# A causal convolution moved from VectorE to GpSimd, in three chunks among the level differences

### What is the reference?

```python
def rglru_group(u_in, gate_in, conv_w, conv_b, w_r, b_r, w_i, b_i, lam, gain):
    b, t, _ = u_in.shape
    u = (causal_dwconv(u_in, conv_w) + conv_b.astype(u_in.dtype)).astype(jnp.float32)
    uh = u.reshape(b, t, RG_HEADS, HEAD_DIM)
    r = jax.nn.sigmoid(jnp.einsum('btnd,nde->btne', uh, w_r.astype(jnp.float32))
                       + b_r.astype(jnp.float32)).reshape(b, t, RG_WIDTH)
    ig = jax.nn.sigmoid(jnp.einsum('btnd,nde->btne', uh, w_i.astype(jnp.float32))
                        + b_i.astype(jnp.float32)).reshape(b, t, RG_WIDTH)
    log_a = -RG_C * r * jax.nn.softplus(-lam.astype(jnp.float32))
    a = jnp.exp(log_a)
    beta = jnp.sqrt(-jnp.expm1(2.0 * log_a))
    _, h = lax.associative_scan(_linear_combine, (a, beta * ig * u), axis=1)
    return head_rmsnorm(h * jax.nn.gelu(gate_in.astype(jnp.float32)), gain)

# in hgrn2_group, for each chunk of tokens
    diff = G[:, :, :, None, :] - G[:, :, None, :, :]
    decay = jnp.where(mask, jnp.exp(jnp.minimum(diff, 0.0)), 0.0)
    scores = jnp.einsum('bhtk,bhsk,bhtsk->bhts', qc, kc, decay)
```

### What does the change do?

The convolution leaves VectorE's program. GpSimd makes it, chunk 0 ahead of the wait for the running sums, chunk 1 ahead of the differences of level 3, chunk 2 ahead of those of level 4. A tap takes two dependent instructions there (multiply into a spare chunk of `z`, then add) where VectorE had one, so a chunk is seven instructions, each waiting for the one before. TensorE waits for GpSimd's mark instead of VectorE's.

```diff
+def conv_pool(k, e, out, src, taps, bias, tmp):
+    e.tensor_scalar(out, src, taps[-1], bias, MUL, ADD).then_inc(*k.POOL())
+    for d in range(1, len(taps)):
+        e.wait_ge(*k.pool())
+        e.tensor_scalar(tmp[:, d:T], src[:, 0:T - d], taps[-1 - d], None, MUL).then_inc(*k.POOL())
+        e.wait_ge(*k.pool())
+        e.tensor_tensor(out[:, d:T], out[:, d:T], tmp[:, d:T], ADD).then_inc(*k.POOL())
+
+
+def rg_conv_pool(k, e, c):
+
+    t, V = k.t, k.V
+    if c == 0:
+        e.wait_ge(*k.act("z", 4))
+        e.wait_ge(*k.dve("hg", "in"))
+    cw = V["rg_conv_w_2"]
+    conv_pool(k, e, t["u"][:, c, :], t["z"][:, c, :], [cw[:, j * 3 + c:j * 3 + c + 1] for j in range(4)], V["rg_conv_b_2"][:, c:c + 1], t["z"][:, 12, :])
+    if c == 2:
+        k.mark("pool_done", "rg", "u")
...
 def decay_less_pool(k, e, nm, n):
 
+    rg_conv_pool(k, e, 0)
     e.wait_ge(*k.dve(nm, "sums"))
     for li in range(1, 9):
+        if li in (3, 4):
+            rg_conv_pool(k, e, li - 2)
         h = LEVELS[li]
...
     if li == 3:
         e.wait_ge(*k.total("rg_in"))
-        e.wait_ge(*k.dve("rg", "u"))
+        e.wait_ge(*k.pool("rg", "u"))
...
-    if li == 1:
-        e.wait_ge(*k.act("z", 4))
-        cw = V["rg_conv_w_2"]
-        for c in range(3):
-            conv_dve(k, e, t["u"][:, c, :], z[:, c, :], [cw[:, j * 3 + c:j * 3 + c + 1] for j in range(4)], V["rg_conv_b_2"][:, c:c + 1])
-        k.mark("dve_done", "rg", "u")
-    elif li == 4:
+    if li == 4:
```

### Where does the old version spend its time?

One profiled execution on the slowest core, in us unless ns is written; L12 is line 12 of the kernel. 1 busy time (PEld: TensorE's weight loads), 2 busy tenths in 40 slices (PEclk: granted clock), 3 DMA queues, 4 the chain that ended last, 5 costly groups with the idle time before them and its releaser, 6 DMA issues. The chain is left out here.

```text
span 2727.6 us, 39356 instructions
## 1 busy us (share of the span) xinstructions
PE 2534.1 (93%) x16728; PEld 1794.2 (66%) x16728; DVE 1335.1 (49%) x1869; ACT 908.5 (33%) x1236; POOL 240.3 (9%) x168
## 2 busy tenths in 40 slices
PE   7979899988999999778999899999999999999998
PEld 6752333332333333268799799998799999897897
DVE  4541122212212221278777765756665755765755
ACT  4431111111111111054555444454444444425443
POOL 3000000000000000011000101262020200102300
PEclk9989999999999999988999999999999999989999
DMA  9768999999999999943365566555466466441462
GB/s 325 241 237 368 427 428 405 428 427 428 428 416 409 428 427 428 380 140 109 129 205 195 167 211 214 164 179 186 155 213 206 155 204 205 147 143 46 156 210 99
DMA packets 248701, 713.71 MB, mean 262 GB/s; under 512 B 12531, under 2 KB 186313, under 8 KB 223622
## 3 DMA queue, kind: packets, MB, share of 16 engines
q1 hardware_dynamic: 237136, 690.26, 66.4%
q10 hardware_dynamic: 9734, 17.02, 1.9%
q0 software_dynamic: 1648, 3.82, 0.4%
HBM read 710.01 MB, written 1.05 MB: 261 GB/s over the span
## 5 line engine op out<-in xcount | busy, mean ns | idle before, releaser
L365 DVE TENSOR_TENSOR lo<-ring,hi 128x2048 fp32r<-128x2048 f32 x251 | 600.9, 2398 | 278.6 <-ACT hi L356 278.6
L356 ACT ACTIVATE hi<-ring 128x2048 fp32r<-128x2048 f32 x251 | 476.4, 1900 | 146.7 <-PE bank L653 114.0
L2020 PE MATMUL bank<-expert,xg 128*64 128x512 f32 x1664 | 396.5, 616 | 41.0 <-DMA expert<-in_w_mlp 40.0
L423 PE MATMUL bank<-x_hi,hi 128*128 128x256 f32 x1568 | 367.5, 279 | 0.0
L423 PE MATMUL bank<-x_lo,hi 128*128 128x256 f32 x1568 | 364.8, 278 | 0.0
L423 PEld LDWEIGHTS bank<-x_hi,hi 128*128 128x128 f32 x1568 | 295.1, 188 | 3.2 <-issue 1.6
L423 PEld LDWEIGHTS bank<-x_lo,hi 128*128 128x128 f32 x1568 | 295.0, 188 | 2.5 <-issue 1.0
L2020 PEld LDWEIGHTS bank<-expert,xg 128*64 128x64 f32 x1664 | 116.2, 140 | 256.9 <-issue 228.0
L2147 DVE TENSOR_TENSOR acc<-bank,acc 128x512 f32<-128x512 f32 x104 | 64.6, 683 | 325.1 <-PE bank L2128 325.1
L428 PE MATMUL bank<-x_hi,lo 128*128 128x256 f32 x1568 | 195.8, 278 | 0.0
L2103 PE MATMUL bank<-expert,aT 128*64 128x512 f32 x832 | 185.1, 596 | 4.9 <-DMA expert<-in_w_mlp 3.1
(11 more groups left out here) (650 smaller groups left out, 3827.2 us busy)
## 6 DMA issues: line engine op xcount, KB each, us to landing
expert<-in_w_mlp SPq DMA_DIRECT2D x192, 2048.0 KB, 18.8
ring<-in_l_ffn_w_in SPq DMA_DIRECT2D x88, 1024.0 KB, 5.0
ring<-in_l_ffn_w_out SPq DMA_DIRECT2D x44, 1024.0 KB, 4.8
ring<-in_w_ada SPq DMA_DIRECT2D x24, 1024.0 KB, 6.9
ring<-in_l_gm_w_in SPq DMA_DIRECT2D x24, 1024.0 KB, 5.2
ring<-in_ffn_w_up SPq DMA_DIRECT2D x22, 1024.0 KB, 5.0
ring<-in_w_in SPq DMA_DIRECT2D x21, 1024.0 KB, 7.4
ring<-in_l_gm_w_out SPq DMA_DIRECT2D x12, 1024.0 KB, 4.8
```

The source lines that it names most:

```text
L356: e.activation(k.half("hi", u), k.slot(j), ACT.Copy).then_inc(*k.up("hi_done"))
L365: e.tensor_tensor(k.half("lo", u), k.slot(k.units[u][0]), k.half("hi", u).bitcast(F32), SUB).then_inc(*k.up("lo_done"))
L423: e.matmul(o, l, r, start=fresh, stop=False, skip_group_check=True)
L2020: i = e.matmul(banks[n][j][h * CAP:(h + 1) * CAP, :], x, W[:, (2 * h + j) * 512:(2 * h + j + 1) * 512], start=c == 0, stop=False, skip_gro ...
```

### How fast was the old version?

| what | value |
|---|---|
| median of 3 runs (lowest to highest) | 2726.93 us (2722.19 to 2731.75) |
| the profiled execution, its time / its span | 2729.38 us / 2727.6 us |
| TensorE matmul busy | 2534.1 us (93%) |
| VectorE busy | 1335.1 us (49%) |
| ScalarE busy | 908.5 us (33%) |
| GpSimd busy | 240.3 us (9%) |
| GpSimd, scalar operation on 128x128 elsewhere in the kernel (`mbias<-wsum,PT`), mean | 766 ns |
| GpSimd, `mbias<-mbias,gbs` 128x128, mean | 649 ns |
| granted TensorE clock, 1228 to 1234 / 1240 to 1242 / 1242 to 1246 / 1246 to 1250 us | 1.00 / 0.65 / 0.75 / 1.00 |

### Faster or slower?

The kernel needs nearly the same time, 0.28% more.

The kernel became slower: 2736.57 us (median of 17 runs) against 2726.93 us (17 runs of the kernel before). The ratio is 1.0028, 95% interval 1.0019 to 1.0037. It is that of the means and comes to 7.6 us; the medians alone lie 9.6 us apart, and this text goes by the ratio. The profiled execution's span is 2735.1 us (2727.6 before). On the page GpSimd's busy time rose from 240.3 to 271.6 us; the shares of TensorE, VectorE and ScalarE stayed as they were. So the page hardly tells anything, and the order in time has to.

What follows compares the result with a forecast made beforehand. The prediction took TensorE as the limit where the change acts. Losing 2.8 us of excess in one turn and 1.5 us of lower clock in the next saves 4.3 us together, giving 2722.7 us, between 2716 and 2731.

Steps and rivals of the forecast that it cites:

- 0.9 us each, 6.4 us a chunk: GpSimd's convolution: estimated price of each 256-wide instruction and of a chunk of seven, from rows of 1.45 and 0.77 us.
- the chunk therefore ends ahead of the sums: GpSimd before the first differences: chunk 0 runs from about 1212.9 to 1219.3, ahead of sums awaited until 1220.13.
- VectorE's 5.6 us of convolution held up level 2, and without them 4.3 us are saved: VectorE before level 2's product: removing 5.6 us of convolution lets it start about 1231.9, saving TensorE 4.3 us.
- the 2.8 us ahead of level 2's scores: TensorE's turn up to level 2's scores: 10.5 us against 7.7 undisturbed, an excess of 2.8 us expected to go.
- the 1.5 us of lower clock behind them: TensorE's turn after level 2's scores: 9.2 us at a lower granted clock after idling; 1.5 us expected to go.
- what follows runs as before: After the levels: TensorE holds what follows, so the 4.3 us saved should stay, 0.16% of the time.
- The other side: GpSimd instructions cost 1.8 us, 12.6 a chunk; differences 5.4 us late, result after 1250; 2736 us. Slower by over 0.3%: 0.07.

### Why was the prediction wrong?

**The main cause.** The kernel is 7.6 us slower because the first chunk of the convolution stands in GpSimd's program ahead of the first differences, which the whole chain of levels needs. It took 12.0 us there, kept these differences back for 5.2 us after the sums were done, and TensorE idled 5.34 us ahead of level 1. From level 0's scores to the gate products TensorE lost 4.4 us by it; the rest came later, at a lower clock (below). With that chunk alone put back on VectorE the kernel ran at 0.9988 of the time before (0.9971 to 1.0004) and TensorE's wait ahead of level 1 was gone; with that chunk alone on GpSimd it ran at 1.0022 (1.0005 to 1.0040), with a wait of 5.08 us.

**The step that failed: "0.9 us each, 6.4 us a chunk", and that the chunk therefore ends ahead of the sums.** The price was right for GpSimd by itself: moved behind the sums, the chunk took 6.1 us, its instructions 0.56 to 0.95 us. From its start at 1211.33 that would have ended at 1217.4, ahead of the sums' end at 1218.12. But in its place the chunk ran alongside a weight split and the very scans that make the sums, and GpSimd stood still for most of that: 5.18 us for the first instruction, 2.26 for the second. The other two chunks took 10.0 and 8.7 us in their places, where an add of 0.73 us took 2.65 us beside a later split and product, and did not hold TensorE up. The prediction priced the chunk from rows of which none had GpSimd working under VectorE's scans, and took it as free because it lay in GpSimd's idle time. Idle time on one engine was not free time, as the two engines hold each other up.

The trace of the kernel before held the warning, in one of the two operations from whose means the price was taken, that with 766 ns on 128x128. It stands there 32 times, on 64 and 128 partitions; the median is 0.61 us, but seven of the 32 took 2.5 to 2.6 us, each while VectorE split a weight block. One of the seven, in the timelines of GpSimd and VectorE, kernel before:

```profile
1799.14 0.61 POOL L3290 TENSOR_SCALAR mbias<-wsum,PT 64x128 f32<-64x128 f32 x1
...
1800.39 2.52 POOL L3290 TENSOR_SCALAR mbias<-wsum,PT 128x128 f32<-128x128 f32 x1
```

```profile
1800.14 2.30 DVE L365 TENSOR_TENSOR lo<-ring,hi 128x2048 fp32r<-128x2048 f32 x1 [1.41 <-ACT hi L356]
```

Six of the seven are on 64 partitions, so the mean of the 128x128 form hid them.

The Trainium skill, page "SBUF — State Buffer", section "Who interferes with whom", states that a VectorE instruction with two inputs in SBUF contends with a GpSimd instruction that reads SBUF, and that the ports they share are an exclusive lock. The trace agrees: 5.18 us against 0.56 us for the same instruction. The prediction had no such term.

**Borne out in part: VectorE's 5.6 us of convolution held up level 2, and without them 4.3 us are saved.** The change itself can't show it: TensorE did not wait ahead of level 2, but neither did it with the whole convolution on VectorE and the first differences held by other writes. With chunk 0 back on VectorE and the other two on GpSimd nothing was held, and TensorE took 24.51 us from level 0's scores to the gate products against 27.46 before: 2.95 of the 4.3 us that were forecast. Of the 2.8 us ahead of level 2's scores 1.4 went, and the 1.5 us of lower clock behind them went whole (7.65 us in place of 9.21). The other 1.4 us stayed as waiting: level 1's scores to level 2's took 9.12 us where an undisturbed turn takes 7.74, with 1.31 us of waiting for VectorE, while GpSimd and VectorE slowed each other (2.88 us for three multiply-adds that took 1.52). The forecast left that out too.

**Left out: the clock afterwards.** The prediction held that what follows runs as before. It did not. From the gate products to the end of block 2 TensorE needed 2.75 us more, in two stretches with a lower granted clock on average (0.61 in place of 0.74 over 10 us, 0.66 in place of 1.00 over 5 us). All four kernels with late first differences show these dips (2.5 to 2.75 us), one of them with no convolution on GpSimd at all; the two kernels without, the one before and the one with chunk 0 on VectorE, do not. So hold and dips go together in six profiles, one of each kernel; by what rule the clock falls there is open. From the end of the sums, 4.3 us up to the gate products and 2.75 us later make 7.0, close to the 7.6 of the runs. Past the end of block 2 the profiles drift apart by some us either way in code that is the same in all, and nothing is put down to the change there: the kernel before with the first differences held was 5.4 us behind there, and its span ended at 2727.4 us against 2727.6. So the closeness of 7.0 to 7.6 is not itself a proof.

**The other side was priced well for another reason.** The rival of the prediction gave first differences 5.4 us late and 2736 us; measured were 5.2 us and 2736.57 us. But it supposed dear instructions, every one of them 1.8 us, and a late result for TensorE's gate products. The result came in time (GpSimd was done at about 1246.7, TensorE asked at 1250.17). The loss was the late start of the levels and the lower clock that followed. That the differences would start late is what this side had right; that its sum came to the measured time is luck.

### What carries over to other kernels?

An idle engine is a good place for work only if its next job on the critical chain can't come due before the work ends: price the work at what it costs beside its neighbour, and put it behind the job that the chain waits for, not ahead of it (no run tried the first chunk there). For GpSimd look at what VectorE runs in the same stretch: where it reads two operands from SBUF, as the split, the scans and the products did here, plan as if the two took turns. When work leaves a busy engine in pieces, test each piece in its place; here one piece of three carried the loss, and the other two, by the trace, a small gain.

### What did the runs show of the hardware?

GpSimd's first instruction began at 1211.33, during VectorE's split, and ended at 1216.51; by the records of the single scans the second began at 1214.58 and the third at 1216.23. At 0.56 us of its own it was not let in at the first change of instruction on VectorE. The other way round, VectorE's product of 0.55 us took up to 1.82 us under GpSimd in the kernel after. Under VectorE's predicated copies, which take their data from PSUM, GpSimd was not slowed: 0.94 us at 1238.93, as with VectorE idle.

On GpSimd, multiplying and adding two scalars per partition on 256 columns took 0.56 us, and a multiplication alone on 253 to 255 columns 0.93 to 0.95 us: the shorter and simpler one was slower. No run tried why.

TensorE's clock did not fall the same way after the same idle time. This is its timeline at the end of block 2, first the kernel before, then the one after; in both it had idled 2.29 us:

```profile
1514.19 0.50 PE L653 MATMUL bank<-hi,f2a_hi 128*128 128x512 f32 x1 [2.29 <-DVE f2a_lo L390]
...
1515.68 0.39 PE L653 MATMUL bank<-hi,f2a_hi 128*128 128x512 f32 x1
```

```profile
1517.72 0.50 PE L653 MATMUL bank<-hi,f2a_hi 128*128 128x512 f32 x1 [2.29 <-DVE f2a_lo L390]
...
1519.78 0.63 PE L653 MATMUL bank<-hi,f2a_hi 128*128 128x512 f32 x1
```

Matmuls of 0.39 us became 0.63 us for some 3 us. The same fall stands there in the other three kernels with late first differences, and not in the one with chunk 0 on VectorE; each had idled 2.29 us. A late start can so cost more than its own length: 5.2 us of hold went with 7.0 us by the end of block 2.
